# Expert routing of a hybrid decoder step: from one block after the output projection to one piece per token tile

## The chip, the cores and the metric

The kernel runs on one core of a Trainium2 chip. The metric is the device time of one execution in microseconds. Before the change it is 1746.57 us, the median of three runs (1742.38 to 1747.7).

## The reference, cut to what matters

One decoder layer on 1056 tokens (1024 of a prompt, 32 new ones of 8 samples), D = 1024 channels, everything in float32. A gated-DeltaNet branch and an S5 branch are merged by gates and projected by `w_o`; then each token goes to two of 32 small feed-forward networks (experts).

```python
mixed = (sigmoid(gate_a) * y_a + sigmoid(gate_b) * y_b) @ w_o
x = x + mixed
tok = rmsnorm(x, norm_ffn_w)
pc = softmax(tok @ w_rc); g_sel = argmax(pc); p_sel = max(pc)       # one of 4 groups
pf = softmax(the 8 columns of (tok @ w_rf) that belong to g_sel)
top_w, top_i = top_k(pf, 2)                                         # two of its 8 experts
top_w = top_w / sum(top_w) * p_sel
for each of the two experts e:                                      # FF = 256
    gate, up = split(tok @ w_eu[e])
    out += top_w[e] * ((silu(gate) * up) @ w_ed[e])
y = rmsnorm(x + out, norm_final_w)
```

The other outputs (conv, delta and S5 states) are made before this point.

## The kernel before, in words

Each engine has its own instruction list, written out by hand, and the lists wait for each other on semaphores. Nothing is scheduled by a tool: the order in the code is the order on the engine. The stages, with their place in the span:

- To about 350 us: input projections (`job`) and the S5 branch. After the last S5 output, the result goes in four pieces to DRAM and back in another layout: SP stores a piece with eight DMAs into `yg_d` (L2137), waits until they have landed, and loads it (L2140) for the GLU matmuls (L783), which need all four pieces. Shortly before, SP fills the rows of `y_d` behind the first 32 tiles (2048 rows of 1024 numbers) with zeros (L2128).
- 350 to 990 us: q, k, v jobs, the delta rule.
- 993 to 1110 us: the two branches' up projections (L972) and their gated sum, `MIX`. DVE then raises `s_mix`.
- 1112 to 1254 us: the output projection (L1004), nine tiles of 128 tokens (the last has 32). For each tile 16 matmuls of 512 columns (two accumulations `o` of eight `k`), after which DVE adds the residual (L1509), ACT sums the squares, and DVE writes the normalized rows `h2` (L1518). Two tiles behind, PE transposes `h2` (`h2_transposed`, L985) and multiplies it by the router's 36 columns (`router`, L994). The last two tiles' turn comes after the projection.
- 1254 to 1317 us: routing. DVE picks group and experts for all nine tiles at once (L1536 to L1551); PE counts by three matmuls how many tokens come before each one on its expert (L1020 to L1022); DVE turns this into a place in a list in which each expert has as many tiles of 128 places as it needs, `pos_i`, and a table of the tiles' experts, `te_i` (L1567 to L1589). POOL writes the token numbers to these places with 18 indirect DMAs (L593) into `idx_d`, SP reads the list back (L2288), and PE transposes it (L1024).
- 1317 to 1690 us: expert tiles. For each tile POOL gathers 128 rows of `h2_d` (L604), PE transposes them (L1030), multiplies by `w_eu` (L1056) and, one tile later, by `w_ed` (L1043); ACT stores the result rows in `y_d` (L2037). SP loads 3 MB of weights for each tile into a ring of three (L2278, L2281), by the expert's number read from `te_i`. `expert_tiles` runs 32 tiles always and, behind a count read from `te_i`, up to four branches of four more.
- From 1690 us: POOL gathers each token's two result rows (L618), DVE adds them with their weights (L1630, L1631), and the final norm is stored.

SP's list is in order: a DMA behind a waiting one is not issued. SP and ACT start DMAs on a queue each (q1 and q10 in the profile), POOL on a third (q0). All three feed the same 16 DMA engines.

## Time and profile before

| | us |
|---|---|
| median of three runs | 1746.57 |
| the profiled execution | 1747.29 |
| its span, first to last instruction | 1745.5 |
| PE busy | 1513.9 (87%) |
| DVE busy | 700.6 (40%) |
| ACT busy | 410.8 (24%) |
| POOL busy | 213.7 (12%) |

The profiled execution's time is 1.8 us more than its span; the rest is start and end. PE is the bound over most of the span. One slice of 44 us stands out in the page's view by slices: PE is busy 0% in it, and its clock is at the lower of its two levels. It lies between the output projection and the first expert tile. In the expert tiles both PE (100%) and the DMA engines (about 370 GB/s) are full.

### The profile page before, as it was taken

The page shows a single profiled execution, that of the slowest core. Times are in us where ns is not written, and L with a number is a line of the kernel's source. Part 1 is how long each engine was busy: PE and PEld are TensorE (multiplying, and loading weights), DVE is VectorE, ACT ScalarE, POOL GpSimd, SP SyncE. Part 2 cuts the span into 40 slices and gives each one's busy share as a digit, 9 for nine tenths or more (in the row PEclk, how much of TensorE's full clock was granted, in tenths as well). Part 3 has the DMA queues.
Part 4 walks back from the last instruction along what each step waited for, and adds up shares of the span by engine and source line. Part 5 has one row for each costly group of instructions (what it writes and reads, how often), then busy time and mean ns, then how long its engine had stood idle before and what let it go on. Part 6 is the DMA issues. An engine that isn't in the chain of part 4 may idle for free. (4 is left out here: it accounts for less than half of the span.)

```text
span 1745.5 us, 15906 instructions
## 1 busy us (share of the span) xinstructions
PE 1513.9 (87%) x5982; PEld 939.8 (54%) x5982; DVE 700.6 (40%) x1088; ACT 410.8 (24%) x675; POOL 213.7 (12%) x222
## 2 busy tenths in 40 slices
PE   3999999989988989599999599999807999999960
PEld 3666666645655656356989366555403444444430
DVE  3595087522344322785785333221241111111118
ACT  6211200115474564231211500011101111111113
POOL 0000000000000000254287000000041000000004
PEclk9999999999999999799899899999958999999995
DMA  5136028521101112424101722211128999999947
GB/s 155 51 87 112 25 74 259 124 77 40 38 25 26 34 31 78 101 61 137 58 1 29 296 75 75 61 62 62 43 72 305 378 366 371 374 369 365 367 139 275
DMA packets 191316, 247.83 MB, mean 142 GB/s; under 512 B 62548, under 2 KB 125432, under 8 KB 190976
## 3 DMA queue, kind: packets, MB, share of 16 engines
q1 hardware_dynamic: 165608, 186.82, 33.9%
q10 hardware_dynamic: 18040, 34.45, 5.1%
q0 software_dynamic: 7584, 25.44, 3.9%
q8 instruction: 53, 0.87, 0.2%
q14 instruction: 31, 0.25, 0.0%
HBM read 188.86 MB, written 57.82 MB: 141 GB/s over the span
## 5 line engine op out<-in xcount | busy, mean ns | idle before, releaser
L651 PE MATMUL P<-arena 128*128 128x352 f32 (+1 forms) x1776 | 557.3, 470 | 0.0
L651 PEld LDWEIGHTS P<-arena 128*128 128x128 f32 (+1 forms) x1776 | 336.9, 193 | 191.7 <-issue 29.5
L1056 PE MATMUL P<-arena 128*128 128x512 f32 x512 | 227.9, 598 | 0.8 <-ACT arena L2026 0.8
L1056 PEld LDWEIGHTS P<-arena 128*128 128x128 f32 x512 | 95.9, 192 | 110.0 <-issue 110.0
L1004 PE MATMUL P<-arena 128*128 128x512 f32 (+1 forms) x288 | 126.8, 595 | 1.9 <-DVEq L1489 1.9
L972 PE MATMUL P<-arena 128*128 128x352 f32 x384 | 115.9, 465 | 9.3 <-DVE arena L1475 9.3
L1043 PE MATMUL P<-arena 128*128 128x512 f32 x256 | 115.3, 593 | 0.9 <-DVE arena L1618 0.9
L1598 DVE COPY arena<-P 128x512 f32<-128x512 f32 x32 | 22.1, 692 | 213.8 <-PE P L1030 213.8
L972 PEld LDWEIGHTS P<-arena 128*128 128x128 f32 x384 | 74.0, 193 | 51.8 <-issue 12.1
L1004 PEld LDWEIGHTS P<-arena 128*128 128x128 f32 (+1 forms) x288 | 50.9, 181 | 66.7 <-issue 64.2
L576 POOL TENSOR_TENSOR arena<-arena,N 64x256 f32<-64x256 f32 x96 | 79.9, 832 | 48.2 <-ACT arena L1960 26.9
L1043 PEld LDWEIGHTS P<-arena 128*128 128x128 f32 x256 | 46.2, 190 | 47.5 <-issue 46.4
L604 POOL DMA_INDIRECT arena<-h_d,arena x32 | 30.3, 945 | 312.7 <-ACT arena L2026 305.9
L1331 DVE SCALAR_TENSOR_TENSOR arena<-arena,par 128x1024 f32<-128x1024 f32 x36 | 46.3, 1285 | 50.1 <-ACT arena L1858 49.3
L2010 ACT ACTIVATE arena<-arena 128x1024 f32<-128x1024 f32 (+1 forms) x9 | 9.5, 1056 | 225.8 <-DVE arena L1509 225.8
L2045 ACT ACTIVATE arena<-P 128x256 f32<-128x256 f32 x32 | 12.3, 384 | 211.0 <-PE P L1056 211.0
L1690 ACT ACTIVATE arena<-P 128x1056 f32<-128x1056 f32 x20 | 21.0, 1050 | 157.3 <-PE P L651 157.2
L1606 DVE COPY arena<-P 128x512 f32<-128x512 f32 x32 | 22.1, 692 | 84.8 <-PE P L1043 84.8
L534 POOL MEMSET arena<- 64x1024 f32 x1 | 0.9, 944 | 386.0 <-ACTq L1819 386.0
L545 POOL TENSOR_SCALAR_AFFINE_SELECT arena<-arena 64x1024 f32<-64x1024 f32 x8 | 17.6, 2206 | 228.7 <-DVE arena L1390 228.5
L1485 DVE TENSOR_TENSOR arena<-P,arena 128x352 f32<-128x352 f32 x24 | 12.6, 525 | 78.4 <-PE P L972 78.4
L1030 PEld LDWEIGHTS P<-shift_id,arena 128*128 128x128 f32 x256 | 30.6, 143 | 22.8 <-issue 16.3
(383 smaller groups left out, 1832.7 us busy)
## 6 DMA issues: line engine op xcount, KB each, us to landing
arena<-in_w_expert_up_dram SPq DMA_DIRECT2D x32, 2048.0 KB, 12.2
arena<-in_w_expert_down_dram SPq DMA_DIRECT2D x32, 1024.0 KB, 7.6
arena<-in_w_in_dram SPq DMA_DIRECT2D x36, 512.0 KB, 3.9
y_d<-arena ACTq DMA_DIRECT2D x32, 512.0 KB, 7.5
gate_d<-arena ACTq DMA_DIRECT2D x16, 528.0 KB, 4.2
arena<-gate_d SPq DMA_DIRECT2D x16, 528.0 KB, 4.5
arena<-in_x_prompt_dram SPq DMA_DIRECT2D x16, 512.0 KB, 4.1
y_d<-zero SPq DMA_DIRECT2D x1, 8192.0 KB, 34.8
```

Of the source, the lines that this page charges most:

```text
L576: ins = pool.tensor_tensor(ring[c % 2][h, :, h], src[h, :, c, :], N1[h, q, :, c].unsqueeze(2).broadcast_to([64, HP, 64]), ALU.mult)
L604: pool.indirect_dma_start(xg[i % 2], None, h2_d, bass.IndirectOffsetOnAxis(idx_i[:, i:i + 1], 0)).then_inc(s_xg[i % 2], 16)
L651: m = pe.matmul(P[0:p, b + j, 0:TBK], w[:, k, 0:p], hT[:, k, TBK * j:TBK * j + TBK], start=f, stop=l)
L972: i = pe.matmul(P[:, o, 0:TBK], w[:, k, 128 * m:128 * m + 128], v[:, k, t:t + TBK], start=k == 0, stop=k == 3)
L1004: m = pe.matmul(P[0:n, b + o, :], MIX[:, k, 128 * i:128 * i + n], W_O[:, k, 512 * o:512 * o + 512], start=k == 0, stop=k == KD - 1)
L1030: m = pe.transpose(bank[:, k * 128:k * 128 + 128], xg[i % 2][:, (k0 + k) * 128:(k0 + k + 1) * 128], ident)
L1043: m = pe.matmul(P[:, b + o, :], hactT[i % 2][:, k, :], WD[i % NWE][:, k, 512 * o:512 * o + 512], start=k == 0, stop=k == 1)
L1056: m = pe.matmul(P[:, i % 2, :], xgT[i % 2][:, k, :], WU[i % NWE][:, k, :], start=k == 0, stop=k == KD - 1)
L1331: link(dve.scalar_tensor_tensor(acc[:, 0:SEQ], raw[:, i:i + SEQ], wcol, acc[:, 0:SEQ], ALU.mult, ALU.add))
L1598: dve.tensor_copy(xgT[i % 2][:, 0:4].rearrange("p a b -> p (a b)"), bk).then_inc(s_xgT6, 1)
L1606: dve.tensor_copy(yo[i % 2][:, 512:1024], P[:, 3 + 2 * (i % 2), :]).then_inc(s_yov, 1)
L1690: act.activation(blocks3(o[:, 0:NT]), P[:, b:b + NBK, 0:TBK], func).then_inc(s_jev, 1)
```

## The change: what it does, and the diff

- **Routing per tile.** While the projection runs, DVE picks group and experts of one tile (`choose`, 19 small instructions) and PE counts places for one tile (`places`, one or two matmuls of 32 columns), within the loop over the nine tiles. `h2_transposed` and `router` run one tile behind instead of two.
- **Fixed places.** Expert e owns the rows 128e to 128e+127 of a new DRAM tensor `x_d`. POOL scatters each tile's `h2` rows there, two indirect DMAs of up to 128 rows of 4 KB a tile (18 in all), as soon as the tile's places are known. Places beyond the 128th of an expert are left out of this scatter. The expert tiles 0 to 31 are then plain loads of 512 KB from `x_d`, and their weights need no table: SP issues the first three tiles' weights once the projection's matmuls are done.
- **`x_d` is cleared first**, since an expert's unused rows are read too: POOL copies the zeroed rows of `y_d` to the two halves of `x_d`, 8 MB each, when the zeros have landed.
- **Overflow.** The list of token numbers, its way through `idx_d`, and the gather from `h2_d` are kept only for tiles beyond the 32nd, within the first branch. The counts, the table and the result rows' places (`ypos_i`) are worked out by DVE within the expert tiles 1 to 4. The count that decides the branches is read after the 32 tiles, not before.
- The buffers for x rows and `h2` rows move to another place in SBUF, so the first loads wait for `s_mix` and not for `s_ya`.

The core of the diff:

```diff
+        x_d = dram("x_d", (E * 128, D))
...
+        xr = [at(q + 2336 + i * D, D) for i in range(2)]
+        h2 = [at(q + 4384 + i * D, D) for i in range(2)]
         yout = [at(q + 6432 + i * D, D) for i in range(2)]
+        junk = yout[0]
...
+            run(0, E)
+            eng.wait_ge(s_te, 1)
             count = eng.value_load(te_i[0:1, NTILE:NTILE + 1], min_val=0, max_val=NTILE)
-            run(0, E)
             for lo in range(E, NTILE, TGROUP):
                 with eng.If(count > lo):
                     run(lo, lo + TGROUP)
-        EARLY = 1
+        EARLY = NWE
...
+            pool.wait_ge(s_yz, 17)
+            half = E * 128 // 2
+            for b in range(2):
+                pool.dma_start(x_d[half * b:half * b + half, :], y_d[128 * E:128 * E + half, :]).then_inc(s_sct, 16)
...
             for i in range(TT_):
                 n = rows(i)
+                pool.wait_ge(s_h2, i + 1)
+                pool.wait_ge(s_pos, i + 1)
                 for j in range(2):
-                    pool.indirect_dma_start(idx_d, bass.IndirectOffsetOnAxis(pos_i[0:n, j, i:i + 1], 0), tokf[0:n, i:i + 1],
-                                            None).then_inc(s_sct, 16)
+                    pool.indirect_dma_start(x_d, bass.IndirectOffsetOnAxis(pos_i[0:n, j, i:i + 1], 0), h2[i % 2][0:n, :],
+                                            None, bounds_check=E * 128 - 1, oob_is_err=False).then_inc(s_h2d[i % 2], 16)
             for b in range(2):
-                pool.wait_ge(s_h2d[b], 16 * ((TT_ + 1 - b) // 2))
-            pool.wait_ge(s_idx, 1)
...
+
+            def further_rows():
...
+                    for j in range(2):
+                        pool.indirect_dma_start(idx_d, bass.IndirectOffsetOnAxis(ypos_i[0:n, j, i:i + 1], 0),
+                                                tokf[0:n, i:i + 1], None).then_inc(s_sct, 16)
+                pool.wait_ge(s_idx, 1)
+
             def run(lo, hi):
+                if lo == E:
+                    further_rows()
                 for i in range(lo, hi):
                     if i >= 2:
                         pool.wait_ge(s_xgT7, i - 1)
                         pool.wait_ge(s_xgT6, i - 1)
-                    pool.indirect_dma_start(xg[i % 2], None, h2_d, bass.IndirectOffsetOnAxis(idx_i[:, i:i + 1], 0)
-                                            ).then_inc(s_xg[i % 2], 16)
+                    if i < E:
+                        pool.dma_start(xg[i % 2], x_d[128 * i:128 * i + 128, :]).then_inc(s_xg[i % 2], 16)
+                    else:
+                        pool.indirect_dma_start(xg[i % 2], None, h2_d, bass.IndirectOffsetOnAxis(idx_i[:, i:i + 1], 0)
+                                                ).then_inc(s_xg[i % 2], 16)
...
+                pe.wait_ge(s_M, i + 1)
+                bank = bank6()
+                m = pe.matmul(bank[:, 0:E], later[:], Mt[:, i, :], start=True, stop=i == 0)
+                if i > 0:
+                    m = pe.matmul(bank[:, 0:E], ones[:], Pfx[:, i, :], start=False, stop=True)
+                if i == TT_ - 1:
+                    m = pe.matmul(bank[:, E:2 * E], ones[:], tot, start=True, stop=True)
+                m.then_inc(s_6, 1)
+
...
-                        if i >= 2 and (o, k) == (0, 5):
-                            h2_transposed(i - 2)
-                        if i >= 2 and (o, k) == (1, 2):
-                            router(i - 2)
-            for i in (TT_ - 2, TT_ - 1):
-                h2_transposed(i)
-                router(i)
-
-            pe.wait_ge(s_M, 1)
-            bank = bank6()
-            f = lambda t: t.rearrange("p a b -> p (a b)")
-            pe.matmul(bank[:, 0:TT_ * E], later[:], f(Mt), start=True, stop=False)
-            pe.matmul(bank[:, 0:TT_ * E], ones[:], f(Pfx), start=False, stop=True)
...
+                link(dve.scalar_tensor_tensor(scratch, v, top, desf[:, 0:n], ALU.is_equal, ALU.mult))
+                link(dve.tensor_reduce(highest, scratch, AX, ALU.max))
+                link(dve.tensor_scalar(o, scratch, highest, None, ALU.is_equal))
+
+            def choose(i):
+                c = slice(i, i + 1)
+                group, chosen = ohg[:, i, :], sc32[:, 0, :].rearrange("p (g e) -> p g e", g=NG)
+                link(dve.tensor_reduce(m4[:, c], lg[:, i, :], AX, ALU.max))
+                first_largest(group, lg[:, i, :], m4[:, c], sc4[:, i, :], e2[:, c], NG)
+                link(dve.tensor_tensor(chosen, lf[:, i], group.unsqueeze(2).broadcast_to([128, NG, EG]), ALU.mult))
+                link(dve.tensor_reduce(fs[:, i, :], chosen.rearrange("p g e -> p e g"), AX, ALU.add))
+                link(dve.tensor_reduce(m8[0][:, c], fs[:, i, :], AX, ALU.max))
+                first_largest(oh8[0][:, i, :], fs[:, i, :], m8[0][:, c], sc8[:, i, :], e2[:, c], EG)
+                link(dve.scalar_tensor_tensor(fm[:, i, :], oh8[0][:, i, :], -1e30, fs[:, i, :], ALU.mult, ALU.add))
+                link(dve.tensor_reduce(m8[1][:, c], fm[:, i, :], AX, ALU.max))
+                first_largest(oh8[1][:, i, :], fm[:, i, :], m8[1][:, c], sc8[:, i, :], e2[:, c], EG)
+                for j in range(2):
...
+                                           oh8[j][:, i, :].unsqueeze(1).broadcast_to([128, NG, EG]), ALU.mult))
+                link(dve.tensor_tensor(Mt[:, i, :], g(E12[0])[:, i, :], g(E12[1])[:, i, :], ALU.add))
+                if i == TT_ - 1:
+                    link(dve.memset(Mt[32:64, i, :], 0.0))
+                    link(dve.memset(Mt[64:128, i, :], 0.0))
+                upto = Pfx[:, i + 1, :] if i + 1 < TT_ else tot
+                dve.tensor_tensor(upto, Pfx[:, i, :], Mt[:, i, :], ALU.add).then_inc(s_M, 1)
+                dve.wait_ge(s_M, i + 1)
+
+            def places(i):
+                bk = bank6()
+                link(dve.tensor_scalar(sc32[:, 0, :], bk[:, 0:E], 128.0, SKIP, ALU.is_ge, ALU.mult))
+                ins = dve.tensor_tensor(slot[:, i, :], bk[:, 0:E], e_slot, ALU.add)
+                if i < TT_ - 1:
+                    read6(ins)
+                else:
+                    link(ins)
+                    read6(dve.tensor_copy(cnt, bk[:, E:2 * E]))
+                link(dve.tensor_tensor(slot[:, i, :], slot[:, i, :], sc32[:, 0, :], ALU.add))
+                for j in range(2):
+                    link(dve.tensor_tensor(sc32[:, j, :], slot[:, i, :], g(E12[j])[:, i, :], ALU.mult))
+                link(dve.tensor_reduce(pos[:, :, i], sc32[:, 0:2, :], AX, ALU.add))
+                dve.tensor_copy(pos_i[:, :, i], pos[:, :, i]).then_inc(s_pos, 1)
+                dve.wait_ge(s_pos, i + 1)
...
             for i in range(TT_):
                 n = rows(i)
                 b = 2 * (i % 3)
                 a = 4 * (i % 2)
                 if i >= 2:
-                    router(i - 2)
+                    places(i - 2)
+                if i >= 1:
+                    router(i - 1)
+                    choose(i - 1)
...
                     dve.wait_ge(s_wb, 48)
                 if i >= 2:
-                    dve.wait_ge(s_h2d[i % 2], 16 * (i // 2))
+                    dve.wait_ge(s_h2d[i % 2], 32 * (i // 2))
+                    dve.wait_ge(s_h2s[i % 2], H2S[i % 2] + 16 * (i // 2))
...
                 dve.scalar_tensor_tensor(h2[i % 2][0:n, :], x1[0:n, i, :], st[0:n, a + 3:a + 4], WB[0:n, :], ALU.mult,
                                          ALU.mult).then_inc(s_h2, 1)
-            router(TT_ - 2)
+            places(TT_ - 2)
             router(TT_ - 1)
+            choose(TT_ - 1)
...
+                    if i == 1:
+                        mixing_weights()
+                        further_tiles()
+                    if i == 2:
+                        owners(0)
+                        owners(1)
+                        tile_table()
+                    if i in (3, 4):
+                        result_rows(i - 3)
+                    if i == 4:
...
                 a = 4 * (i % 2)
-                if i >= 2:
-                    h2_tile(i - 2)
+                if i >= 1:
+                    h2_tile(i - 1)
                 act.wait_ge(s_x1, i + 1)
...
+            sp.wait_ge(s_mix, 1)
             for i in range(TT_):
...
-                e = sp.value_load(te_i[0:1, i:i + 1], min_val=0, max_val=E - 1)
+                e = i if i < E else sp.value_load(te_i[0:1, i:i + 1], min_val=0, max_val=E - 1)
                 sp.dma_start(WU[b], w_eu[0, e].rearrange("(k p) f -> p k f", p=128)).then_inc(s_w[b], 16)
                 if i >= NWE:
                     sp.wait_ge(s_dn, i - NWE + 1)
                 sp.dma_start(WD[b], w_ed[0, e].rearrange("(k p) f -> p k f", p=128)).then_inc(s_wd[b], 16)
-            sp.wait_ge(s_te, 1)
+            sp.wait_ge(s_wt, TT_)
             for i in range(EARLY):
                 expert(i)
-            sp.wait_ge(s_sct, 16 * 2 * TT_)
-            sp.dma_start(idx_n[:], idx_d.rearrange("(t p) a -> t (p a)", p=128)).then_inc(s_idn, 16)
-
-            for b in range(2):
-                sp.wait_ge(s_xg[b], 16)
-
             def run(lo, hi):
+                if lo == E:
+                    sp.wait_ge(s_sct, 32 + 16 * 2 * TT_)
+                    sp.dma_start(idx_n[:], idx_d.rearrange("(t p) a -> t (p a)", p=128)).then_inc(s_idn, 16)
                 for i in range(max(lo, EARLY), hi):
                     expert(i)
```

What this does to the lists, at the places that matter. First PE within the output projection, about one tile's turn (L1004 and L1040 the projection, L985 and L1011 the transposes, L994 and L1020 the router, L1026 and L1028 the place counts). Before:

```order
L1004 MATMUL P<-arena 128x512 [waits s_x1]
L1004 MATMUL P<-arena 128x512 x5
L985 MATMUL P<-shift_id,arena 128x128 [waits s_7f,s_6f,s_h2]
L985 MATMUL P<-shift_id,arena 128x128 x7
L1004 MATMUL P<-arena 128x512 x5
L994 MATMUL P<-arena 128x36 [waits s_6f,s_7f]
L994 MATMUL P<-arena 128x36 x7
L1004 MATMUL P<-arena 128x512 x5
```

And after:

```order
L1040 MATMUL P<-arena 128x512 [waits s_x1]
L1040 MATMUL P<-arena 128x512 x3
L1026 MATMUL P<-arena,later 128x32 [waits s_6f,s_M]
L1028 MATMUL P<-arena,ones 128x32
L1040 MATMUL P<-arena 128x512 x3
L1011 MATMUL P<-shift_id,arena 128x128 [waits s_7f,s_6f,s_h2]
L1011 MATMUL P<-shift_id,arena 128x128 x7
L1040 MATMUL P<-arena 128x512 x4
L1020 MATMUL P<-arena 128x36 [waits s_6f,s_7f]
L1020 MATMUL P<-arena 128x36 x7
L1040 MATMUL P<-arena 128x512 x5
```

Two matmuls and a wait for DVE (s_M) are new in each turn; the transposes stand one matmul later in it, and take the tile just finished instead of the one before it.

Second POOL, from the end of the setup to its first work of the delta rule (s_yz is raised when the zeros of `y_d` have landed). Before:

```order
L529 MEMSET arena 128x4x8 [waits s_const] x2
L534 MEMSET arena 64x16x64 [waits s_free,s_const]
L535 MEMSET arena 64x16x64 [waits s_pool]
```

And after:

```order
L536 MEMSET arena 128x4x8 [waits s_const] x2
L543 DMA x_d<-y_d 128x16384 [waits s_yz,s_const]
L543 DMA x_d<-y_d 128x16384
L545 MEMSET arena 64x16x64 [waits s_free]
L546 MEMSET arena 64x16x64 [waits s_pool]
```

Two copies are new, each as 128 rows of 16384 numbers, and nothing on POOL waits for them before the first scatter.

Third POOL from the end of the projection to the expert tiles. Before:

```order
L593 DMA idx_d<-arena 6144x1 [waits s_pool,s_pos,s_zid]
L593 DMA idx_d<-arena 6144x1 x17
L496 TENSOR_LOAD te_i [waits s_te,s_idx,s_yz,s_h2d1,s_h2d0]
L496 ISA x2
L604 DMA arena<-h2_d,arena 128x1024 x2
```

And after, the last of the scatters and what follows:

```order
L605 DMA x_d<-arena 4096x1024 [waits s_pos,s_h2]
L605 DMA x_d<-arena 4096x1024
L630 DMA arena<-x_d 128x1024 [waits s_h2d1,s_h2d0]
L630 DMA arena<-x_d 128x1024
L630 DMA arena<-x_d 128x1024 [waits s_xgT6,s_xgT7] x30
L504 TENSOR_LOAD te_i [waits s_te,s_yod1,s_yod0]
L504 ISA x2
```

Only the last tile's two scatters stand behind the projection, and the load of the count has moved behind the expert tiles.

## Rows read from the trace of the kernel before

**Rows 1.** Stretches of the span: length, busy time of each engine, clock, DMA.

```profile
1260.00:1280.00 20.00, 7.02 (x44) 5.92 (x43) 11.61 (x54) 2.00 (x4) 0.00 (x0) 0.51 0.10 31
1280.00:1300.00 20.00, 0.00 (x0) 0.00 (x0) 8.28 (x23) 0.00 (x0) 12.69 (x13) 0.50 0.46 120
...
1450.00:1500.00 50.00, 50.00 (x154) 24.67 (x153) 9.58 (x18) 7.29 (x14) 3.78 (x4) 1.00 1.02 371
```

**Rows 2.** Timeline, last projection tile to first expert matmul.

```profile
1254.56 1.21 DVE L1509 TENSOR_TENSOR arena<-P,arena 32x1024 f32<-32x1024 f32 x1 [4.01 <-PE P L1004]
1257.55 1.27 DVE L1518 SCALAR_TENSOR_TENSOR arena<-arena,st 32x1024 f32<-32x1024 f32 x1
...
1259.68 0.44 SPq L2271 DMA_DIRECT2D idx_d<-arena  x1
...
1262.86 1.03 PE L985 MATMUL P<-shift_id,arena 32*128 32x32 f32 x8 [0.60 <-issue]
...
1265.77 0.18 DVE L1499 COPY arena<-P 32x32 f32<-32x32 f32 x1
...
1266.84 0.20 DVE L1531 TENSOR_TENSOR arena<-arena 128x36 f32<-128x36 f32 x1
1267.07 0.20 DVE L1532 TENSOR_TENSOR arena<-arena 128x36 f32<-128x36 f32 x1
...
1278.14 0.47 PE L1022 MATMUL P<-arena,ones 128*128 128x32 f32 x2
...
1282.54 0.17 DVE L1577 CAST arena<-arena 128x9 int32<-128x9 f32 x1
...
1283.65 1.20 POOL L593 DMA_INDIRECT idx_d<-arena  x1 [171.58 <-DVEq L1578]
...
1305.51 0.86 POOL L593 DMA_INDIRECT idx_d<-arena  x1 [0.30 <-issue]
1308.52 0.33 SPq L2288 DMA_DIRECT2D arena<-idx_d  x1
...
1312.88 0.98 POOL L604 DMA_INDIRECT arena<-h_d,arena  x1 [6.51 <-issue]
...
1317.06 1.97 PE L1030 MATMUL P<-shift_id,arena 128*128 128x128 f32 x8 [6.26 <-DMA arena<-h_d,arena]
```

**Rows 3.** Timeline of one projection tile and the next.

```profile
1216.52 9.69 PE L1004 MATMUL P<-arena 128*128 128x512 f32 x22
...
1221.15 1.23 DVE L1509 TENSOR_TENSOR arena<-P,arena 128x1024 f32<-128x1024 f32 x1 [3.97 <-PE P L1004]
...
1226.05 1.04 PE L985 MATMUL P<-shift_id,arena 128*128 128x128 f32 x8
...
1231.21 1.87 PE L994 MATMUL P<-arena 128*128 128x36 f32 x16
...
1237.55 1.23 DVE L1509 TENSOR_TENSOR arena<-P,arena 128x1024 f32<-128x1024 f32 x1 [3.97 <-PE P L1004]
```

**Rows 4.** Chain that ended last: the count's load, one expert tile.

```profile
1311.35 0.51 POOLq L496
1311.88 0.19 POOLq L496
...
1343.32 6.87 PE P L1056 x16
1350.19 0.87 PE P L1030 x8
1351.06 3.44 PE P L1043 x8
1354.50 0.22 PE P L1066 x2
```

**Rows 5.** DMA issues of the whole span: count, size, median us to landing.

```profile
y_d<-arena ACTq DMA_DIRECT2D x32, 512.0 KB, 7.5
gate_d<-arena ACTq DMA_DIRECT2D x16, 528.0 KB, 4.2
...
y_d<-zero SPq DMA_DIRECT2D x1, 8192.0 KB, 34.8
...
arena<-h_d,arena POOLq DMA_INDIRECT x32, 5.8
```

**Rows 6.** DMA issues from 250 to 450 us.

```profile
y_d<-arena ACTq DMA_DIRECT2D x4, 528.0 KB, 2.6
```

**Rows 7.** DMA issues from 240 to 303 us.

```profile
gate_d<-arena ACTq DMA_DIRECT2D x4, 528.0 KB, 5.1
```

**Rows 8.** The zero store: queue time ns, first and last start.

```profile
L2128 SPq DMA_DIRECT2D y_d<-zero x1: 592/592/592, 267.8 to 267.8; - x1
```

**Rows 9.** Timeline, the last of the four pieces through `yg_d`.

```profile
337.64 3.63 SPq L2137 DMA_DIRECT2D yg_d<-arena  x8
342.97 0.34 SPq L2140 DMA_DIRECT2D arena<-yg_d  x1
...
346.89 3.01 PE L783 MATMUL P<-arena 128*128 128x408 f32 x8 [0.94 <-DMA arena<-yg_d]
```

168 lines of the change are left out of this document (85 added, 83 removed).

## The prediction

> **What bounds the kernel now.** I read the stretches of the span first. In the expert tiles PE is busy 50 of 50 us at its upper clock (1.00, 2.4 GHz), and the DMA engines move 371 GB/s. Between projection and expert tiles PE does 7 us in one stretch of 20 and nothing in the next, with the clock at the lower level (0.50, 1.2 GHz) [rows 1]. The routing is a plain hole in PE's work. The timeline of that hole shows what fills it, all in series [rows 2]: the last tile's residual and norm on DVE (1254.56 to 1258.82), its transposes and router columns (1262.86, in SBUF at 1265.95), DVE's choice for all tiles, the place counts, the places at 1282.71, 18 scatters of token numbers on POOL (1283.65 to 1306.37), the list's way back (SP at 1308.52), the first gather at 1312.88, and PE's first transpose at 1317.06. Last I read the S5 end, where the change puts 16 MB of copies: the fourth piece's stores start at 337.64, its load at 342.97, and PE waits for that load until 346.89 [rows 9].
>
> **Added in the projection.** Nine tiles have seven turns of transposes and router before, eight after. A projection matmul is two records of 0.44 us (22 in 9.69), a turn of transposes 1.04, of the router 1.87 [rows 3]; a tile with both lasts 1237.55 - 1221.15 = 16.4 us, of which the 32 projection records are 13.7. One more turn costs 2.7 us. The place counts inside the loop are seven turns of four records (the first of two), priced as the router's 16 records of 36 columns in 1.87 us, 0.12 each: 3.1 us. The last tile's residual so starts at 1254.56 + 5.8 = 1260.4.
>
> Does DVE keep up? `choose` is 19 small instructions, `places` 7, at 0.23 us each (1266.84 to 1267.07 [rows 2]): 6 us, with some 5 of old work in a tile of 16.9. The order may bite. On PE the transposes come 6.5 us into a tile (seven matmuls of 0.86, the counts 0.5), the router's end at 12.8 (four more matmuls, 1.04, 1.87). DVE has the logits at 13.2 and ends `choose` at 17.6, so the next residual is 0.7 us late. Then `h2` is there at 5 us and its bank free at 5.5, which PE wants at 6.5: hidden, with 1 us to spare. A tile's two scatters start about 6.5 us into the tile after next, take 2 x 1.3 us to issue and 5.8 to land [rows 5], and must be over when DVE rewrites `h2` 20 us into it: hidden.
>
> **The chain after the projection.** With X = 1260.4: norm written at X + 4.3, as before. DVE must first read the previous tile's counts out of the bank that the transposes need (0.5): transposes at X + 4.9. Logits in SBUF 3.1 later (1262.86 to 1265.95): X + 8.0. `choose`, here with two memsets, 4.7: X + 12.7. Three matmul pairs of 32 columns at 0.47 and the handing over, 1.8: X + 14.5. `places`, 8 x 0.23: X + 16.3. POOL starts 0.94 after the places (1282.71 to 1283.65) and issues two (0.97, 0.30, 0.86): X + 19.4 [rows 2]. The landing of 32 rows of 4 KB is not in the trace: 2.15 us for the token numbers (1306.37 to 1308.52 [rows 2]) is the lower bound, 5.8 for 128 such rows with full queues the upper [rows 5]. I take 3.0, near the first because a quarter of a megabyte is little, not at it because weights are under way: X + 22.4. The load of tile 0 took 4.2 us from issue to PE (1312.88 to 1317.06 [rows 2]), 5.8 beside full queues; I take 5.8, with the weights flowing: X + 28.2 = 1288.6.
>
> PE's first transpose moves from 1317.06 to 1288.6: **-28.5 us**, by the bounds of the two landings -25 to -32. The weights don't decide it: SP is free for them after 1259.68 [rows 2] plus the 5.8, so near X + 5, three tiles' are 9.4 MB, 25 us at 371 GB/s, and the first tile's 3 MB take 8 of them. PE comes out of idleness at the lower clock in both versions, so the first tile's slow start is the same.
>
> **Expert tiles.** Their number is 32 in both (32 gathers [rows 5]). That no expert exceeds one tile I worked out from the reference's router on its inputs: the fullest gets 87 rows of 128. No branch is entered, and the way through `idx_d` is gone. A tile costs PE 6.87 + 0.87 + 3.44 + 0.22 = 11.40 us [rows 4], with loads of the same 512 KB. DVE's late routing work (up to 2.9 us a tile in four tiles) stands where DVE is busy 9.6 of 50 us [rows 1]: 0. If it delayed the copy that the next matmuls need, each of the four could cost at most its 2.9.
>
> **End.** POOL reads the count after the 32 tiles, ahead of the gathers of the results: 0.51 + 0.19 us with its own steps [rows 4]. **+0.8 us.** At the front its going is already in the -28.5.
>
> **The copies.** They start when the zeros have landed, 267.8 + 34.8 = 303 [rows 5, 8]. No DRAM-to-DRAM transfer is in the trace. Each moves 8 MB; at the expert tiles' rate 23 us, at the zero store's 34.8, and twice that if reading and writing count apart. Both: 45 to 139 us, until 349 at the earliest. All four pieces of the S5 result fall in it. PE needs the fourth 9.25 us after its first store, with 0.94 us of waiting already [rows 9], and what is late there is late for good, since PE's list is in order and nearly full from there to the projection. How much slower is a transfer beside a full queue? A gather of 512 KB 5.8 against 4.2; a store of `y_d` 7.5 [rows 5] against 2.6 [rows 6]: factors 1.4 to 2.9, on 9.25 us 4 to 17 us. I take a fair half of the engines, factor 2: **+9 us**. Pieces come 12 us apart, so a doubled chain does not pile up. The low end is 0, if the copies fill gaps only; the far end is the third rival's.
>
> **Sum.** -28.5 + 0.8 + 9 = -18.7. The profiled execution took 1747.29, so 1728.6; the median of the runs is 0.7 below it. Forecast 1729.
>
> **Rivals.** First, *the copies are free*. For it: a gate store on ACT's queue beside the zero store took 5.1 us [rows 7] against 4.2 over the span [rows 5]. Against: those zeros went in rows of 512 bytes. Time: 1747.3 - 27.7 = 1719.6.
>
> Second, *the pieces wait behind whole rows*. The copies' rows are 64 KB (16384 numbers), eight per DMA engine in each copy. At the zero store's rate one takes 34.8 / 8 = 4.4 us, at the full rate 2.8. If an engine ends such a row before it turns to another queue, SP's queue moves one small bit per row, and the stores and loads of the later pieces come after the copies. With their end at 349, what is left (9 us for the last piece, up to 6 of the third) puts the GLU at 358 to 364, 11 to 18 us late: 1731 to 1738, about 1735.
>
> The Trainium skill speaks for this one: the page DMA: Bandwidth & Descriptors, section Queues, rings and completion order, says that each DMA engine takes turns among its queues packet by packet and drains a whole packet before it switches. By that rule the sum is this rival's 1735, by the factors of the rows 1729. No row here has a long-row transfer beside a short one, so the trace decides neither.
>
> Third, on the *other side*: the same waiting, with copies that are slow. Place: the fourth piece's load before the GLU. With the copies over at 373 (34.8 each) the GLU starts at 382 to 388, 35 to 41 us late: 1747.3 - 27.7 + 38 = 1758, and at 139 us far more. It decides from 27.7 us of delay on, from copies that last beyond some 362.
>
> Fourth, *DVE does not keep up* and PE waits for the transposes: 1 us in seven turns makes 1736, the rest as forecast.
>
> **How the numbers follow.** Forecast case 0.42, free copies 0.20, waiting behind rows 0.18, slower 0.14, DVE late 0.06. The likeliest case alone covers 1722 to 1738. For 8 in 10 I go from 1717 (free copies and short landings, 0.05 below) to 1751 (0.11 above, most of the third rival). Faster by over 0.3% (5.2 us, about what a measurement of this kernel tells from no change) takes the first, second and fourth rival and the forecast nearly whole: 0.79. Within 0.3% are the longest delays of the second and the shortest of the third: 0.09. Slower: 0.12.
>
> **What would show it.** PE's first expert matmul some 28 us earlier; between the last residual and it two POOL scatters only, and no read of `idx_d`. Projection tiles of 16.9 us without PE waiting for DVE. Two L543 copies, and the start of the GLU matmuls: 356 in the forecast, 347 if free, beyond 374 if the change loses, with the same shift at the start of the projection. The prediction is wrong if the shift at the GLU is another, if it is made up before the projection, or if the last scatter takes more than 6 us to land.

## The result and the profile after

The changed kernel takes 1758.73 us (median of 5 runs, 1756.00 to 1761.99), the kernel before 1744.90 us in the same comparison (5 runs, 1742.38 to 1747.70): ratio 1.0069, 95% interval 1.0054 to 1.0085. (The ratio is not the quotient of the two medians, which is 1.0079 and lies within the interval.) It is slower by 0.7%. Forecast were 1729 us and a range of 1717 to 1751: the sign is wrong, and the time lies outside the range. The third rival, on the other side, had named this time (1758) and its place; by two errors that cancel, as shown below.

The profiled execution took 1758.73 us, its span is 1756.9, 11.4 more than before. First the stretches of the span, in the columns of [rows 1]:

```profile
300.00:350.00 50.00, 47.94 (x218) 31.12 (x216) 27.09 (x42) 7.27 (x8) 1.28 (x2) 1.00 1.04 348
350.00:400.00 50.00, 12.95 (x32) 6.69 (x32) 2.24 (x2) 1.44 (x4) 0.00 (x0) 0.62 0.58 169
1280.00:1300.00 20.00, 20.00 (x67) 7.23 (x65) 10.64 (x43) 2.04 (x4) 1.92 (x2) 1.00 0.20 79
1300.00:1330.00 30.00, 4.57 (x35) 3.82 (x34) 10.83 (x48) 3.33 (x7) 4.85 (x6) 0.57 0.80 298
1450.00:1500.00 50.00, 50.00 (x148) 24.10 (x147) 8.53 (x16) 6.31 (x12) 2.11 (x4) 1.00 1.01 362
```

The old hole is shorter, and there is a new one: from 350 to 400 us PE is busy for 13 of 50 us, and its granted clock falls to 0.62. The timeline of the S5 end, which answers to [rows 9], shows what PE waits for:

```profile
305.62 4.08 SPq L2216 DMA_DIRECT2D yg_d<-arena  x8
306.21 1.28 POOL L543 DMA_DIRECT2D x_d<-y_d  x2 [300.32 <-DMA y_d<-zero]
...
363.17 0.34 SPq L2219 DMA_DIRECT2D arena<-yg_d  x1
363.56 3.86 SPq L2216 DMA_DIRECT2D yg_d<-arena  x8
369.24 0.34 SPq L2219 DMA_DIRECT2D arena<-yg_d  x1
...
375.26 0.34 SPq L2219 DMA_DIRECT2D arena<-yg_d  x1
375.64 3.90 SPq L2216 DMA_DIRECT2D yg_d<-arena  x8
381.25 0.34 SPq L2219 DMA_DIRECT2D arena<-yg_d  x1
...
385.24 4.95 PE L809 MATMUL P<-arena 128*128 128x408 f32 x8 [36.31 <-DMA arena<-yg_d]
```

The first piece before the change, from the same view:

```profile
302.63 3.68 SPq L2137 DMA_DIRECT2D yg_d<-arena  x8
...
308.12 0.34 SPq L2140 DMA_DIRECT2D arena<-yg_d  x1
```

The first piece's stores, issued with the copies, take 57.6 us instead of 5.5, counted from their issue to that of the load behind them: their load is issued at 363.17, after the second copy has landed (issued at 306.9, landed 54.2 later, at 361.1). Then all four pieces go through one after the other, 6 us each, since SP's list waits for each piece's landing. GLU begins 79.6 us behind the first store; before it was 44.3 (302.63 to 346.89). The difference is 35.3 us. (The whole S5 end came 3 us later in this execution; in the executions below the first store lies anywhere from 302.1 to 305.7, with no relation to the edit. So I give times behind it.)

The other side, the timeline from the last residual to the first expert transposes, answers to [rows 2]:

```profile
1300.72 1.21 DVE L1597 TENSOR_TENSOR arena<-P,arena 32x1024 f32<-32x1024 f32 x1
...
1305.41 1.03 PE L1011 MATMUL P<-shift_id,arena 32*128 32x32 f32 x8 [4.04 <-DVE arena L1607]
...
1308.08 9.68 SPq L2359 DMA_DIRECT2D arena<-in_w_expert_down_dram  x1
...
1313.28 0.64 PE L1026 MATMUL P<-arena,later 128*128 128x32 f32 x2 [5.22 <-DVE arena L1566]
...
1316.49 0.17 DVE L1582 CAST arena<-arena 128x2 int32<-128x2 f32 x1
1317.54 0.88 POOL L605 DMA_INDIRECT x_d<-arena  x1 [8.03 <-DVE arena L1582]
...
1318.72 0.87 POOL L605 DMA_INDIRECT x_d<-arena  x1 [0.30 <-issue]
...
1324.15 1.18 POOL L630 DMA_DIRECT2D arena<-x_d  x2 [4.56 <-DMA x_d<-arena]
1330.74 1.54 PE L1060 MATMUL P<-shift_id,arena 128*128 128x128 f32 x6 [15.96 <-DMA arena<-x_d]
```

From the residual to PE it is 30.0 us now and was 62.5. The routing did nearly what it was to do, and the copies cost more than it gained.

### The profile page after: what moved, and what is told of

It reads as the page before. It is cut to its first block, busy times and chain, and to the rows that moved or that the text cites. A ratio compares the mean times of both kernels' runs of the same rounds, so it can differ in the third digit from the quotient of the medians.

```text
span 1756.9 us, 15996 instructions
## 1 busy us (share of the span) xinstructions
PE 1520.2 (87%) x6011; PEld 945.5 (54%) x6011; DVE 735.9 (42%) x1297; ACT 410.8 (23%) x675; POOL 203.3 (12%) x224
## 4 chain that ended last, share of the span: by engine, by line
PE 63%; DVE 13%; ACT 8%; issue 5%; DMA 3%; another core or an unknown queue 3%; POOL 2%; SPq 2%; ACTq 1%; POOLq 0%; DVEq 0%
PE P L677 16%; PE P L1089 11%; PE P L1040 7%; PE P L998 7%; PE P L1073 5%; PE P L809 2%; POOL arena L587 2%; PE P L833 2%; PE P L1060 2%; DVE arena L1363 1%; DVE arena L1437 1%; PE P L1020 1%; ACT arena L1956 1%; DVE arena L1439 1%
## 5 line engine op out<-in xcount | busy, mean ns | idle before, releaser
L1089 PEld LDWEIGHTS P<-arena 128*128 128x128 f32 x512 | 95.7, 192 | 109.7 <-issue 109.7
L1040 PE MATMUL P<-arena 128*128 128x512 f32 (+1 forms) x288 | 128.9, 597 | 1.9 <-DVEq L1521 1.9
L998 PEld LDWEIGHTS P<-arena 128*128 128x128 f32 x384 | 74.0, 193 | 51.7 <-issue 12.0
L1040 PEld LDWEIGHTS P<-arena 128*128 128x128 f32 (+1 forms) x288 | 50.2, 181 | 62.3 <-issue 59.8
L1073 PEld LDWEIGHTS P<-arena 128*128 128x128 f32 x256 | 46.2, 190 | 47.5 <-issue 46.4
L809 PE MATMUL P<-arena 128*128 128x408 f32 (+1 forms) x96 | 34.4, 504 | 43.1 <-DMA arena<-yg_d 36.3
L1363 DVE SCALAR_TENSOR_TENSOR arena<-arena,par 128x1024 f32<-128x1024 f32 x36 | 46.2, 1285 | 50.1 <-ACT arena L1939 49.3
L630 POOL DMA_DIRECT2D arena<-x_d x32 | 17.0, 532 | 325.4 <-ACT arena L2106 320.9
L809 PEld LDWEIGHTS P<-arena 128*128 128x128 f32 x96 | 18.2, 200 | 59.5 <-DMA arena<-yg_d 36.9
L1060 PEld LDWEIGHTS P<-shift_id,arena 128*128 128x128 f32 x256 | 30.6, 143 | 32.4 <-issue 16.3
L1060 PE MATMUL P<-shift_id,arena 128*128 128x128 f32 x256 | 34.1, 277 | 16.0 <-DMA arena<-x_d 16.0
## 6 DMA issues: line engine op xcount, KB each, us to landing
arena<-in_w_expert_up_dram SPq DMA_DIRECT2D x32, 2048.0 KB, 14.1
```

Of the source, the lines that this page charges most:

```text
L809: m = pe.matmul(bank[:, 0:sn * KS], wglu[:, k, 128 * j:128 * j + 128], ygT[:, k, s0:s0 + sn, :].rearrange("p a b -> p (a b)"), start=k == ...
L998: i = pe.matmul(P[:, o, 0:TBK], w[:, k, 128 * m:128 * m + 128], v[:, k, t:t + TBK], start=k == 0, stop=k == 3)
L1040: m = pe.matmul(P[0:n, b + o, :], MIX[:, k, 128 * i:128 * i + n], W_O[:, k, 512 * o:512 * o + 512], start=k == 0, stop=k == KD - 1)
L1060: m = pe.transpose(bank[:, k * 128:k * 128 + 128], xg[i % 2][:, (k0 + k) * 128:(k0 + k + 1) * 128], ident)
L1073: m = pe.matmul(P[:, b + o, :], hactT[i % 2][:, k, :], WD[i % NWE][:, k, 512 * o:512 * o + 512], start=k == 0, stop=k == 1)
L1089: m = pe.matmul(P[:, i % 2, :], xgT[i % 2][:, k, :], WU[i % NWE][:, k, :], start=k == 0, stop=k == KD - 1)
```

## Experiments

All are compared with the kernel before on the same chip; "ratio" is the time over that of the kernel before, "interval" its 95% interval. "Behind the first store" is the start of the GLU matmuls minus the issue of the first piece's stores. Its value is 44.3 us before, 79.6 in the changed kernel.

**1. The copies in a quiet place.** (`e1_quiet`) The two copies move from POOL's front into its delta loop, ahead of the fourth chunk (about 880 us).

```diff
-            pool.wait_ge(s_yz, 17)
-            for b in range(2): pool.dma_start(x_d[...], y_d[...]).then_inc(s_sct, 16)
...
             for c in range(NC_):
+                if c == 3:
+                    pool.wait_ge(s_yz, 17)
+                    for b in range(2): pool.dma_start(x_d[...], y_d[...]).then_inc(s_sct, 16)
```

> The changed kernel with its two copies into x_d issued later, by POOL in the delta rule's loop (chunk 3), where hardly any DMA runs. Theory (all of the loss is the copies beside the S5 pieces): the GLU starts near 348 us again, the kernel takes 1758.7 - 37 = about 1721. Rival (part of the loss is the routing within the projection, or the copies cost wherever they stand): above 1735.

Measured: 1722.62 us (1721.79 to 1723.66), ratio 0.9852, interval 0.9831 to 0.9872. Its timeline:

```profile
302.44 3.66 SPq L2217 DMA_DIRECT2D yg_d<-arena  x8
309.01 0.34 SPq L2220 DMA_DIRECT2D arena<-yg_d  x1
...
342.80 0.34 SPq L2220 DMA_DIRECT2D arena<-yg_d  x1
...
346.87 3.01 PE L810 MATMUL P<-arena 128*128 128x408 f32 x8 [1.10 <-DMA arena<-yg_d]
...
1264.30 1.21 DVE L1598 TENSOR_TENSOR arena<-P,arena 32x1024 f32<-32x1024 f32 x1
...
1294.36 1.97 PE L1061 MATMUL P<-shift_id,arena 128*128 128x128 f32 x8 [15.99 <-DMA arena<-x_d]
```

GLU is back at 44.4 us behind the first store, and the way from residual to PE is the same 30.1 us. The loss is the place of the copies; without it the change gains 26 us (1748.58 - 1722.62).

**2. The copies alone.** (`e3_before_copies`) The kernel before, with the two copies at POOL's front and nothing else of the change.

```diff
+        x_d = dram("x_d", (E * 128, D))
...
             pl = Count(pool, s_pool)
+            pool.wait_ge(s_yz, 17)
+            for b in range(2): pool.dma_start(x_d[...], y_d[...]).then_inc(s_sct, 16)
...
-            sp.wait_ge(s_sct, 16 * 2 * TT_)
+            sp.wait_ge(s_sct, 32 + 16 * 2 * TT_)
```

> The kernel before with the two copies alone added at the changed kernel's place (their result is not read). Theory: the GLU starts at 382 to 386 us, the kernel takes 1745 + 37 = 1782. Rival (the delay at the GLU is partly made up before the end): under 1775.

Measured: 1783.68 us (1782.03 to 1786.94), ratio 1.0203, interval 1.0178 to 1.0228; GLU 79.3 us behind the first store. They cost 35.1 us with the old routing, 36 with the new (1758.73 against 1722.62, two comparisons). The two parts add up to within some 3 us: the product of the ratios of experiments 1 and 2 is 1.0052, the changed kernel's is 1.0069.

**3. Half of it.** (`e4_half`) One copy at its place, the other ahead of the fourth chunk.

> The changed kernel with one of the two copies at its place and the other in the delta rule's loop. The copies then block for 27 us in place of 54: SP gets through at about 334, and with the same 25 us for the four pieces in series after that, the GLU starts at 358 us, 1732. Rival (the pieces overlap once freed, and the delay is the block alone): 348, 1722.

Measured: 1736.68 us (1735.59 to 1738.54), ratio 0.9937, interval 0.9916 to 0.9958; GLU 55.7 us behind the first store, 11.4 late. The GLU's start came as expected (358.5), the whole 5 us above the expected 1732. The copy landed 29.5 us after its issue, the first piece's load was issued 32.2 us after its stores. Half the bytes cost a third, since the pieces come 12 us apart and go through in 6: the time after the copy makes up for some.

**4. Rows of 4 KB.** (`e2_rows4k`) The copies at their place, with rows of 4 KB instead of 64 KB.

```diff
-                pool.dma_start(x_d[...], y_d[...])
+                pool.dma_start(x_d[...].rearrange("(t p) d -> p t d", p=128),
+                               y_d[...].rearrange("(t p) d -> p t d", p=128))
```

> The changed kernel with the same two copies at the same place, their 8 MB each cut into rows of 4 KB in place of 64 KB. Theory (a DMA engine ends a row before it serves another queue, and then serves one short row of it): the pieces pass between the short rows, the GLU starts at 355 to 365 us in place of 385, the kernel takes 1729 to 1739. Rival (the copies' bytes alone fill the engines, whatever the row): the GLU again near 385, 1758. Second rival (a queue's whole DMA goes first): 1758 too, and the first piece's stores land only when the copies end.

Measured: 1752.99 us (1748.33 to 1756.67), ratio 1.0026, interval 1.0014 to 1.0037; GLU 73.5 us behind the first store. My theory had said 1729 to 1739, so it was only partly right. The timeline shows that the pieces pass, but slowly:

```profile
302.07 4.46 SPq L2217 DMA_DIRECT2D yg_d<-arena  x8
...
319.04 0.34 SPq L2220 DMA_DIRECT2D arena<-yg_d  x1
319.43 3.81 SPq L2217 DMA_DIRECT2D yg_d<-arena  x8
345.09 0.34 SPq L2220 DMA_DIRECT2D arena<-yg_d  x1
345.48 3.98 SPq L2217 DMA_DIRECT2D yg_d<-arena  x8
365.62 0.34 SPq L2220 DMA_DIRECT2D arena<-yg_d  x1
```

Two more things are in this trace. The copies last longer in these rows: the second one landed 61.2 us after its issue, at about 365, instead of 54.2. And SP's own loads are slower: that of the first piece landed 9.7 us after its issue (3.6 before the change), with the second piece's stores behind it in the same queue.

**5. Rows of 1 KB.** (`e5_rows1k`) Eight DMAs of 2048 rows of 256 numbers each.

> The changed kernel with the copies at their place, as eight DMAs of 2048 rows of 1 KB instead of two of 64 KB rows. Theory (turns): each DMA engine serves the queues by turns, one row each, so a short row of the S5 stores waits for one row of the copies. With 4 KB rows the trace showed 1538 packets of SP's queue beside 2145 of POOL's in 30 us, POOL's row 0.19 us and a short one some 0.05: slowed by 4 to 5. With 1 KB rows a turn costs about as much as the short row itself: slowed by about 2. GLU at 350 to 358, the whole at 1724 to 1733 us, though the copies themselves last 60 to 90 us instead of 54 and cover more of what follows. Rival (load): what slows the pieces is that the engines are full while 16.8 MB are moved, whatever the rows: GLU at about 376 as with 4 KB rows, 1750 to 1756 us.

Measured: 1756.47 us (1754.50 to 1761.81), ratio 1.0055, interval 1.0037 to 1.0074; GLU 75.6 us behind the first store. It did not test what it was made for: the trace has 1458 packets of POOL's queue with 5.80 MB from 325 to 346 us, 4 KB each. Rows of 1 KB went out in the same packets as rows of 4 KB.

**6. The same bytes from SBUF.** (`e9_from_sbuf`) Eight DMAs of 2 MB that write zeros from the SBUF tile `zero` in rows of 512 bytes, on POOL's queue.

```diff
+            for b in range(8):
+                pool.dma_start(x_d[512 * b:512 * b + 512, :].rearrange("(p t) d -> p (t d)", p=128)
+                                   .rearrange("p (a b) -> p a b", b=128),
+                               zero[:].unsqueeze(1).broadcast_to([128, 32, 128])).then_inc(s_sct, 16)
```

> The changed kernel with x_d filled at the same place (POOL's queue, 306 us) and with the same 16.8 MB, but from the SBUF tile of zeros, in packets of 512 B, as the store behind the first 32 tiles makes them, in eight DMAs of 2 MB. Theory (turns, one packet each): in the changed kernel POOL's and SP's queues moved 113 packets each from 325 to 345 us, with 4 KB rows 1400 beside 1372. A piece's stores are 64 packets on each engine. A 64 KB packet took 2.63 us, a 4 KB one 0.184 us, and a piece's stores from SBUF 0.043 to 0.057 us a packet. A 512 B packet of zeros took 34.8 us / 1024 = 0.034 us. So a turn costs 0.09 instead of 0.06 us and a piece's stores 2 us more than their 5.3, its load as much: the pieces keep up with S5 and GLU begins at 348 to 354 us, although the filling lasts to 370 us or later; 1722 to 1729 us in all. The run with rows of 1 KB did not try this, since its packets in the records had 4 KB. Rival (load): the engines are as full as with the copies, and the pieces wait for them whatever the packets: GLU at 372 to 385, 1748 to 1758 us.

Measured: 1760.02 us (1751.74 to 1765.88), ratio 1.0066, interval 1.0047 to 1.0085; GLU 81.3 us behind the first store. My theory failed here, and part of the reason is as in 5: the records have 522 packets of 2.12 MB, again 4 KB each, from 308 to 317 us. POOL also issued the filling in three lots (305.7, 337.1 and 368.5), and it lasted beyond 386 us, so it reached all four pieces.

**7. The same from ACT's queue.** (`e10_act_512`) As 6, but two DMAs of 8.4 MB from ACT, behind the first tanh.

> As e9_from_sbuf, x_d is filled from the SBUF tile of zeros, 16.8 MB, from 305 us on, but from ACT's queue (q10) instead of POOL's. In e9 POOL's queue carried these 512 B rows in packets of 4 KB and 0.24 us (856 packets, 3.44 MB from 308 to 322 us), and POOL sent them in three lots, so that test changed the queue's packets less than it meant to. SP's queue carried the same kind of store in packets of 512 B (13861 packets, 7.10 MB). Theory (turns, one packet each): on ACT's queue the packets are of 512 B and 0.034 us, a turn costs 0.09 us, a piece's 64 turns 6 instead of 3.6 us: loads of the pieces at 312 to 314, 324, 336, 346; GLU at 348 to 356, though the engines are full until 370 to 375; 1720 to 1730 us. Rival (load): GLU at 370 to 385, 1745 to 1760 us.

Measured: 1760.48 us (1757.23 to 1760.95), ratio 1.0074, interval 1.0049 to 1.0099. The time says little on the pieces, because ACT stood in its own issue, and S5 with it (timeline):

```profile
303.10 31.44 ACTq L1878 DMA_DIRECT2D x_d<-zero  x2
...
334.58 1.11 ACT L1869 ACTIVATE arena<-arena 128x1088 f32<-128x1088 f32 x1 [35.22 <-issue]
```

The first piece still says something: stores at 303.01, load at 318.28, 15.3 us, though the packets beside it were of 512 bytes now. I had expected 9 to 11. The theory "one packet each in turn, so beside short packets the stores lose little" has fallen.

**8. The copies from ACT's queue.** (`e11_act_64k`) The change's two DRAM copies, rows of 64 KB, from the same point in ACT's list.

> The changed kernel with its two DRAM-to-DRAM copies (rows of 64 KB) issued from ACT's queue instead of POOL's, at the same 305 us. Control to e10_act_512: same queue, same bytes, long rows. Theory (turns): packets of 64 KB on this queue too, 2.6 us a turn, so the pieces wait until the copies end at 360 us as in the changed kernel: first load at 359 to 364, GLU at 382 to 386, 1754 to 1762 us. Rival (it is POOL's queue, not the packet): on ACT's queue the copies no longer hold SP's stores, GLU at 348 to 360, 1720 to 1735 us.

Measured: 1760.45 us (1755.39 to 1762.23), ratio 1.0074, interval 1.0047 to 1.0101; GLU 79.8 us behind the first store, as with POOL's queue. For rows of 64 KB it does not matter whether POOL or ACT issues them. Here the theory's number held.

**What the queues sent.** These are the rows by queue (packets, MB, share of the 16 engines) from the DMA view, each of a stretch in which SP's queue had stores under way. Before, 305 to 310 us, SP's queue alone (the queue rests for part of this stretch):

```profile
q1 hardware_dynamic: 845, 0.57, 52.5%
```

The changed kernel, 325 to 345 us (rows of 64 KB on q0, a gate store on q10):

```profile
q0 software_dynamic: 113, 6.36, 92.7%
q10 hardware_dynamic: 52, 0.22, 2.7%
q1 hardware_dynamic: 113, 0.05, 0.9%
```

The copies on ACT's queue (experiment 8), 306 to 350 us:

```profile
q10 hardware_dynamic: 241, 14.75, 99.5%
q1 hardware_dynamic: 244, 0.12, 0.9%
```

Rows of 4 KB (experiment 4), 327 to 344 us:

```profile
q0 software_dynamic: 1227, 4.96, 83.7%
q1 hardware_dynamic: 1140, 0.56, 12.7%
```

Rows of 512 bytes on ACT's queue (experiment 7), 306 to 317 us:

```profile
q10 hardware_dynamic: 5280, 2.70, 83.8%
q1 hardware_dynamic: 918, 0.45, 23.5%
```

The counts of the first two pairs are nearly equal, 113 to 113 and 241 to 244: one row of 64 KB for each of SP's 0.5 KB. A row takes 92.7% x 20 x 16 / 113 = 2.6 us of one of the 16 engines (2.9 in the second pair). A piece's stores, eight DMAs of 68 KB in rows of 544 bytes, are 1024 packets, 64 for each engine: 64 turns of 2.6 us would be 168 us, and the two copies have only 16 rows for each engine, so the stores end when the copies end. The trace of the changed kernel shows it: SP's queue sends 466 packets from 358 us, when all long rows but one have started, to its load at 363.2. SP's queue sends 5.6 packets a us in both pairs (113 in 20, 244 in 44), 67 beside rows of 4 KB, 83 beside rows of 512 bytes, and alone at least 169. From 64 KB to 4 KB its rate rises by 12. Below that, eight times shorter rows give only a quarter more, and then 5.8 of the other queue's packets go for one of SP's, some 3 KB.

The Trainium skill says in DMA: Bandwidth & Descriptors, section Queues, rings and completion order, that an engine takes turns packet by packet; the equal counts beside rows of 64 KB agree, and those beside rows of 4 KB nearly (1227 to 1140). The Trainium skill's section SWDGE vs HWDGE vs iDMA of the same page, in its table on what GpSimd builds, puts a packet at up to 4096 bytes by preference and at most 64 descriptors. POOL's 4 KB records in 5 and 6 agree; its rows of 64 KB went whole, one to a turn. The 3 KB of ACT's queue are not explained by these runs.

**9. Half the bytes in rows of 4 KB.** (`e12_half4k`) As experiment 3, with the copy at its place as in 4. It tests the two terms that were left.

> As e4_half (one of the two copies at its place, the other in the delta rule), but the copy at its place goes in rows of 4 KB. What the runs so far left of the turns: beside packets of 64 KB SP's queue sent 5.5 to 8 packets a us, beside packets of 4 KB or less 50 to 83, alone 169; below 4 KB nothing was gained. So two terms: a long packet holds the other queues, and the load alone slows the short packets by 2 to 3. Expected by both terms: the copy is over at about 335; the first piece is loaded at 319 instead of 335, the second, begun at 319, at 338 to 341 (e4: 341), the third at 344 to 347 and the fourth at 350 to 354. GLU at 354 to 358, 0 to 5 us sooner than e4's 358.5; 1732 to 1737 us. Rival (only packet length counts): with 4 KB rows the pieces keep their rhythm, GLU at 347 to 350, 1722 to 1727 us.

Measured: 1732.62 us (1726.87 to 1738.52), ratio 0.9894, interval 0.9857 to 0.9931; GLU 53.9 us behind the first store, 1.8 sooner than in 3. The first load came 16.8 us after its stores (32.2 in 3), the second 36.3 (38.2), the third 42.3 (44.1). Both terms held in these times, though the copy took 35.0 us from issue to landing and not the expected 32 (29.5 in 3). The rival, that packet length is all, would have had GLU at 44 to 47. The two kernels' intervals overlap, so the comparison with 3 rests on the traces.

**10. All stores first.** (`e7_stores_first`) The copies as they are; SP issues the stores of all four pieces and then the four loads.

```diff
             for j in range(4):
                 sp.wait_ge(s_y5, j + 1)
                 for s in range(L): sp.dma_start(yg_d[...], Y5[...]).then_inc(s_ygd, 16)
-                sp.wait_ge(s_ygd, 16 * L * (j + 1))
+            for j in range(4):
+                sp.wait_ge(s_ygd, 16 * L * 4)
                 sp.dma_start(ygT[:, j], ...).then_inc(s_ygT, 16)
```

> The changed kernel, copies at their place and as they are, but SP issues the stores of all four pieces before it waits for them, and then the four loads. In the changed kernel the four pieces went one after the other behind the copies' end (loads at 363.2, 369.2, 375.3, 381.3), 22 us from the first load to the GLU's start. Theory (a list in order makes the wait longer): all 32 stores land at 361 to 366, the four loads go together and land 5 to 10 us later, GLU at 368 to 375, 10 to 17 us sooner than 385.2, the whole at 1742 to 1749 us. Rival: the stores take their 6 us a piece whenever they go, since they share the same engines: GLU at 382 to 386 and 1756 to 1760 us.

Measured: 1754.40 us (1750.93 to 1758.02), ratio 1.0044, interval 1.0028 to 1.0061; GLU 74.2 us behind the first store, 5.4 sooner than the changed kernel. I had expected 10 to 17. The stores of three pieces after the copies' end still ran until 370.8, and the four loads together took 8 us. So of the 24 us from the copies' end to the GLU (361.1 to 385.2) the list's order is some 5, and the transfers themselves the rest.

**11. Behind the pieces.** (`e6_behind_pieces`) POOL waits for the fourth piece's load before it issues the copies (348.5 us in its trace).

```diff
+            pool.wait_ge(s_ygT, 80)
             pool.wait_ge(s_yz, 17)
```

> The changed kernel with the copies issued by POOL once the fourth piece of the S5 output has been loaded (wait for all five transfers of s_ygT), at about 347 us, 41 us later than in the changed kernel. Rows of 64 KB as there. Theory: only the four pieces' way through DRAM can't bear the copies; the loads of the weights that follow are one job or more ahead of PE, so GLU begins at 347 to 349 and PE waits less than 5 us more between 347 and 410: 1722 to 1729 us. Rival: any load that shares the engines with 64 KB rows comes late by tens of us, the weights of the next jobs too: PE waits 15 to 40 us between 350 and 410, 1737 to 1760 us.

Measured: 1729.27 us (1724.50 to 1731.86), ratio 0.9888, interval 0.9857 to 0.9918; GLU 44.1 us behind the first store. That is as expected; the whole lies just above the expected 1722 to 1729. It is slower than the quiet place by some 7 us, and some 6 of them are a second way through DRAM, that of `y2_d` by ACT's queue behind the GLU (`y_d` in the profile, whose names leave numbers out). ACT's next work waits for its last store there, and PE for ACT. First this kernel, whose GLU starts at 347.95, then experiment 1 (346.87):

```profile
412.83 1.13 ACT L1907 ACTIVATE arena<-P,abp 8x1056 f32<-8x1056 f32 x1 [25.12 <-DMA y_d<-arena]
...
434.62 3.89 PE L863 MATMUL P<-arena,head_ones 128*128 128x352 f32 x6 [7.92 <-ACT arena L1990]
```

```profile
427.27 2.04 PE L863 MATMUL P<-arena,head_ones 128*128 128x352 f32 x6 [1.63 <-ACT arena L1990]
```

From the start of the GLU to this matmul it is 86.7 us here and 80.4 there, and PE waits 7.92 us before it instead of 1.63. The two stores that it issued under the copies landed after 30 us (median), against 2.6 in [rows 6]. The weights of the next jobs, which SP had ordered ahead, came in time.

**12. The first expert alone.** (`e8_first_alone`) As experiment 1, but SP waits for tile 0's rows before it issues the second and third expert's weights.

```diff
             sp.wait_ge(s_wt, TT_)
-            for i in range(EARLY):
+            expert(0)
+            sp.wait_ge(s_xg[0], 16)
+            for i in range(1, EARLY):
                 expert(i)
```

> As e1_quiet (copies in the delta rule, 1722.6 us), but SP issues only the first expert's weights at the projection's end and waits for tile 0's rows before it issues those of the second and third. Theory (weights slow the last scatter and the first load): the last scatter lands in 3.0 instead of 4.6 us after its issue and tile 0's rows in 5.8 instead of 6.4 to 6.6 us, so PE starts 1.5 to 2.5 us sooner; the second expert's weights, issued some 7 us ahead of tile 0's end, are there in time: 1720 to 1721.5 us. Rival: the second and third weights now come late, PE waits for them at the second or third tile by 2 to 6 us: 1723 to 1728 us.

Measured: 1719.32 us (1718.16 to 1721.90), ratio 0.9838, interval 0.9810 to 0.9865. This is the fastest of all. The interval overlaps that of experiment 1, so the gain is read from the trace. Here, and POOL's line in experiment 1 behind it:

```profile
1266.17 1.21 DVE L1598 TENSOR_TENSOR arena<-P,arena 32x1024 f32<-32x1024 f32 x1
...
1287.46 1.17 POOL L631 DMA_DIRECT2D arena<-x_d  x2 [2.39 <-DMA x_d<-arena]
1291.28 1.97 PE L1061 MATMUL P<-shift_id,arena 128*128 128x128 f32 x8 [11.04 <-DMA arena<-x_d]
```

```profile
1287.92 1.17 POOL L631 DMA_DIRECT2D arena<-x_d  x2 [4.71 <-DMA x_d<-arena]
```

POOL waits 2.39 us for the last scatter instead of 4.71, and tile 0's rows reach PE 3.8 us after their issue instead of 6.4. From the residual to PE it is 25.1 us instead of 30.1, twice the 1.5 to 2.5 us that I had expected; 3.3 us of it show in the medians (1722.62 against 1719.32, two comparisons). PE waits for no weights in the tiles that follow.

Not tried: to leave `x_d` unfilled. The rows that no token takes would then hold undefined numbers.

## Why the prediction was wrong, step by step

- **The failed step is "The copies: +9 us".** It measured 35.3 us. The working took a factor from transfers that share the engines with their like (1.4 to 2.9) and put it on one piece's 9.25 us. Two things were wrong in it. A row of 64 KB holds an engine 2.6 us for each 0.5 KB of the other queue, so the factor was over 10 (57.6 us for 5.5). And the wait fell on the first piece, with three more behind it in SP's list: "a doubled chain does not pile up" holds for a factor of 2 and not for this one.
- **The rule of packets had been weighed and given 0.18 + 0.14.** The second rival had the mechanism and was out in two numbers: it let the copies end at 349 (bound 45 us; 54.2 measured, end 361), and it put 9 to 15 us of transfers behind that end, where three to four pieces of 6 us in series were left (24 us). The third had 373 as the end and 9 to 15 behind it, and hit 1758 by two errors that cancel: the end 12 us too late, the tail 9 to 15 too short.
- **-28.5 us for the routing: the mechanism right, 2 us too good.** It measured -26.3: -32.5 from the last residual to PE (-34.3 forecast) and +6.2 in the projection (+5.8). The terms behind the last residual (X, here 1300.7), with the forecast in brackets: transposes X + 4.7 (4.9), place counts done X + 14.1 (14.5), places X + 15.9 (16.3), last scatter issued X + 18.9 (19.4), landed X + 23.4 (22.4), PE X + 30.0 (28.2). The landing was 4.56 and not 3.0, near the upper bound and not the lower; the load 6.6, beyond 5.8. Experiment 12 shows the cause of both: the second and third expert's weights in flight. (Two sums of the prediction are slightly off: its two landings give -25.7 to -30.9 for this term and not -25 to -32, and -18.7 gives 1728 for the median and not 1729.)
- **+5.8 in the projection: 6.2.** The projection's first matmul is in these lines, before and after:

```profile
1111.35 32.88 PE L1004 MATMUL P<-arena 128*128 128x512 f32 x76 [1.89 <-DVEq L1489]
```

```profile
1151.36 20.01 PE L1040 MATMUL P<-arena 128*128 128x512 f32 x46 [1.89 <-DVEq L1521]
```

  From it to the last residual it is 143.2 us before and 149.4 after (149.4 in experiment 1 too). DVE did not fall behind: after the projection's start (1.9 us) PE waits for it 0.5 us in all until the last residual. The fourth rival was none.
- **From the GLU to the projection: +1.7, forecast at nothing.** The last residual came 46.2 us later than before, of which 38.4 were there at the GLU and 6.2 arose in the projection. The rest arose between the two (764.5 us before, 766.1 after). The new routing is not needed for it: with the copies alone (experiment 2) it is 767.4. The cause stays open.
- **The count at the end, +0.8: too small to see.** From the last store of `y_d` to the first gather it is 6.67 us, and was 7.16.
- **The bill:** +3.0 (a later S5 end in this execution), +35.3 (copies), +1.7 (GLU to projection), +6.2 (projection), -32.5 (behind it), -2.3 (expert tiles and end) = +11.4, against 11.4 of span.

What stays open: how an engine divides its time among queues when packets are shorter than 4 KB. The runs give rates (67 to 83 packets a us), and no rule for them.

## What to carry to other kernels

A bulk transfer with long rows is not hidden because its own end is early enough. Ask which short-row chain through DRAM runs beside it, count that chain's packets per engine, and multiply by the time of one row of the bulk; if that exceeds the bulk's length, the chain waits for its end. Here that was 64 x 2.6 = 168 us against 54. (With rows of 4 KB the same product is 64 x 0.19 = 12 us, and the first piece's stores took 17.0.) Put the bulk where no chain through DRAM is on the path: shorter rows or another engine's queue moved 6 us at most here, the place moved 36. The same holds on a small scale for weights issued before the last small transfer that the next stage needs.

## What was not expected of the hardware

- Two DRAM-to-DRAM copies of 8.4 MB, with little beside them, took 54.2 us from the second one's issue: 310 GB/s, reading and writing together counted once. In experiment 1, in the delta rule, 51.7.
- Rows of 1 KB (DRAM to DRAM) and of 512 bytes (SBUF to DRAM) left POOL's queue in records of 4 KB; the same 512-byte rows stood as 512-byte records on ACT's and SP's queues.
- An engine that issues 16.8 MB in rows of 512 bytes stood 31.4 us in the issue (ACT, two DMAs). With rows of 64 KB the same two issues took 1.27 us.
- A plain DMA of 512 KB costs POOL 0.53 us to issue, an indirect one 0.87 to 1.07.
